# Up projections of three layers as seven block products instead of eight, with block sums of the weights on GpSimd

### What does this kernel compute?

```python
# layer 1: 1024 -> 4096 -> 1024, 512 tokens
f_lat = squared_relu_mlp(modulate(h_lat, sh_f_l, sc_f_l), ff_w1[i], ff_w2[i])
...
# layers 2 and 3: 1024 -> 2 * 2816 = 5632, then 2816 -> 1024
def conv_ffn(h, w_up, w_conv, b_conv, w_down):
    u = dwconv_centred(h @ w_up, w_conv, b_conv)
    g, v = jnp.split(u, 2, axis=-1)
    return (jax.nn.silu(g) * v) @ w_down
```

### Which lines change?

Layers 1, 2 and 3 make their up projection in pairs of output blocks. For a pair, the weights are seen as 2 x 2 blocks (two halves of the 1024 inputs, two output blocks of 128 channels), and the turned tokens as 2 x 2 blocks (two halves of the inputs, two halves of the tokens). The product is then made from seven block products P1 to P7 and sums of blocks, in place of eight. Each block product is 4 matmuls over 256 tokens (layers 1 and 3) or 384 (layer 2).

A ring tile is now one pair (256 channels, 1 MB, the first half of a slot). GpSimd writes four sums of its blocks, each 128 x 512, into the second half of the slot. VectorE makes four block sums of the tokens, once in each stage. ScalarE copies P1 out of PSUM, and VectorE makes the four quarters of the result with seven additions for each pair, each of which adds one PSUM bank to a quarter in SBUF. The filter of layers 2 and 3 reads its row from SBUF, and the filter of a pair's second row is put between the second and the third addition of the next pair. At the start of a stage P1 and P2 of the first two pairs, which need no sums, are made ahead. Layer 0 is left as it was.

```diff
+        PAIRS = {1: 16, 2: NF2, 3: NF2}
+        PAIRS_ORDER = [L for L in layers if L in PAIRS]
...
+            def pairs(w, n):
+
+                wv = w.rearrange("(k p) n -> p k n", p=128)
+                with sp.Fori(0, n // 2, 1) as i:
+                    for s in range(2):
+                        load(ring(state["t"] % 2, 8, 256), wv[:, :, bass.ds(i * 512 + s * 256, 256)], i, 2)
+                state["t"] += n - 2
...
+                    pairs(d["ff_w1"][L] if L < 2 else d["w_ffn_up_2"][L - 2], PAIRS[L])
...
+        def token_sums(L):
+
+            n = 64 * tiles_of(L)[0]
+            x = 16384 if L == 1 else 18432
+            return [big(x + i * 4 * n, 4, n) for i in range(3)]
+
+        def weight_blocks(slot):
+
+            w = RING[:, slot, 0:2048].rearrange("p (k n) -> p k n", k=8)
+            lo, hi, one, two = slice(0, 4), slice(4, 8), slice(0, 128), slice(128, 256)
+            return w[:, lo, one], w[:, hi, one], w[:, lo, two], w[:, hi, two]
+
+        def weight_sums(slot):
+
+            return [RING[:, slot, 2048 + 512 * i:2560 + 512 * i].rearrange("p (k n) -> p k n", k=4) for i in range(4)]
+
+        def pair_rows(L, p):
+
+            if L == 1:
+                return hidden(1)[:, 2 * p:2 * p + 2, :]
+            if L == 3:
+                return big(21504 + p % 2 * 1024, 2, LAT)
+            if p % 2 == 0:
+                return big(23040, 2, TOK)
+            return GATE[:, 0].rearrange("p l n -> p (l n)")[:, 0:2 * TOK].rearrange("p (a n) -> p a n", a=2)
+
+        def quarters(L, p):
+
+            r, n = pair_rows(L, p), 64 * tiles_of(L)[0]
+            return r[:, 0, 0:n], r[:, 0, n:2 * n], r[:, 1, 0:n], r[:, 1, n:2 * n]
+
+        def product_banks(L, p):
+
+            return ((0, 2, 3), (1, 4, 5))[p % 2] if tiles_of(L)[0] == NT else ((4, 0, 1), (5, 2, 3))[p % 2]
...
+            def paired_up(L, old):
+
+                t0, ntok, n0 = T0[L, "up"], tiles_of(L)[0], pairs_before(L)
+                n = 64 * ntok
+                lo, hi = slice(0, 4), slice(4, 8)
+                b11, b21, b22, t1 = UT[:, lo, 0:n], UT[:, hi, 0:n], UT[:, hi, n:2 * n], UT[:, lo, n:2 * n]
+                t2, t3, t4 = token_sums(L)
+                settled[:] = []
+
+                def product(bank_, a, b):
+                    for k in range(4):
+                        m = mm(bank(bank_, n), a[:, k, :], b[:, k, :], start=k == 0, stop=k == 3)
+                    return m
+
+                def done(m):
+                    m.then_inc(S("products_done"), 1)
+
+                def one(p):
+                    ba, _, _ = product_banks(L, p)
+                    a11, _, _, _ = weight_blocks(weights(t0 + p))
+                    if p >= 2:
+                        pe.wait_ge(S("quarters_taken"), 7 * (n0 + p - 2) + 5)
+                    else:
+                        half_freed(old, ba)
+                        seen(L, "f", ntok // 2 - 1)
+                    done(product(ba, a11, b11))
+
+                def two(p):
+                    ba, _, _ = product_banks(L, p)
+                    _, a12, _, _ = weight_blocks(weights(t0 + p))
+                    pe.wait_ge(S("first_product_taken"), n0 + p + 1)
+                    done(product(ba, a12, b21))
+
+                def six_and_five(p):
+                    _, bb, bc = product_banks(L, p)
+                    s1, s2, _, _ = weight_sums((t0 + p) % 2)
+                    pe.wait_ge(S("weight_sums"), 4 * (n0 + p + 1))
+                    if p == 0:
+                        pe.wait_ge(S("token_sums_ready"), PAIRS_ORDER.index(L) + 1)
+                    if p >= 2:
+                        pe.wait_ge(S("quarters_taken"), 7 * (n0 + p - 1))
+                    else:
+                        half_freed(old, bb)
+                        half_freed(old, bc)
+                    done(product(bb, s2, t2))
+                    done(product(bc, s1, t1))
+
+                def seven_three_four(p):
+                    ba, bb, _ = product_banks(L, p)
+                    _, _, _, a22 = weight_blocks((t0 + p) % 2)
+                    _, _, s3, s4 = weight_sums((t0 + p) % 2)
+                    pe.wait_ge(S("quarters_taken"), 7 * (n0 + p) + 1)
+                    done(product(bb, s3, t3))
+                    pe.wait_ge(S("quarters_taken"), 7 * (n0 + p) + 3)
+                    done(product(ba, s4, b22))
+                    pe.wait_ge(S("quarters_taken"), 7 * (n0 + p) + 4)
+                    used(product(bb, a22, t4))
...
+                one(0)
+                two(0)
+                turn_tokens(L, "f", ntok - 1)
+                one(1)
+                two(1)
+                for p in range(2):
+                    six_and_five(p)
+                    seven_three_four(p)
+                for p in range(2, PAIRS[L]):
+                    one(p)
+                    six_and_five(p)
+                    two(p)
+                    seven_three_four(p)
...
+                def sums_of_tokens(t):
+
+                    f, freed = turned[L, "f", t + ntok // 2]
+                    dve.wait_ge(f.free, freed)
+                    x = slice(t * 128, t * 128 + 128)
+                    y = slice(n + t * 128, n + t * 128 + 128)
+                    step(V.tensor_tensor(t3[:, :, x], UT[:, hi, y], UT[:, lo, y], ALU.subtract))
+                    step(V.tensor_tensor(UT[:, lo, y], UT[:, lo, y], UT[:, lo, x], ALU.subtract))
+                    step(V.tensor_tensor(t2[:, :, x], UT[:, hi, y], UT[:, lo, y], ALU.subtract))
+                    step(V.tensor_tensor(t4[:, :, x], UT[:, hi, x], t2[:, :, x], ALU.subtract))
+
+                taken = {"n": 7 * n0}
+
+                def take(ins):
+
+                    taken["n"] += 1
+                    ins.then_inc(S("quarters_taken"), 1)
+                    dve.wait_ge(S("quarters_taken"), taken["n"])
+
+                def produced(p, name):
+
+                    dve.wait_ge(S("products_done"), products_done(L, p, name))
+
+                def convolved(p, c):
+
+                    j = 2 * p + c
+                    row, y = pair_rows(L, p)[:, c, :], CONV_Y[:, j % 2, :]
+                    if 2 <= j < NF2 + 2:
+                        dve.wait_ge(S("gates_done"), NF2 * second.index(L) + j - 1)
+                    w = lambda a: CONV_W2[:, a, j:j + 1]
+                    step(V.tensor_scalar(y[:, 0:2 * n], row, w(1), w(3), ALU.mult, ALU.add))
+                    for a, b in ends:
+                        step(V.scalar_tensor_tensor(y[:, a + 1:b], row[:, a:b - 1], w(0), y[:, a + 1:b], ALU.mult, ALU.add))
+                    for a, b in ends:
+                        step(V.scalar_tensor_tensor(y[:, a:b - 1], row[:, a + 1:b], w(2), y[:, a:b - 1], ALU.mult, ALU.add))
+                    if c:
+                        post("rows_convolved")
+                    if j < NF2:
+                        post("channels_convolved")
+                    else:
+                        h = hid[:, j - NF2, 0:2 * n]
+                        step(V.tensor_tensor(h, h, y[:, 0:2 * n], ALU.mult))
+
+                for t in range(ntok // 2 - 1):
+                    sums_of_tokens(t)
+                sums_of_tokens(ntok // 2 - 1)
+                post("token_sums_ready")
+                for p in range(PAIRS[L]):
+                    ba, bb, bc = product_banks(L, p)
+                    q11, q12, q21, q22 = quarters(L, p)
+                    dve.wait_ge(S("first_product_taken"), n0 + p + 1)
+                    produced(p, "P6")
+                    take(V.tensor_tensor(q21, q12, bank(bb, n), ALU.add))
+                    produced(p, "P5")
+                    take(V.tensor_tensor(q22, q21, bank(bc, n), ALU.add))
+                    if L >= 2 and p:
+                        convolved(p - 1, 1)
+                    produced(p, "P2")
+                    take(V.tensor_tensor(q11, q12, bank(ba, n), ALU.add))
+                    produced(p, "P7")
+                    take(V.tensor_tensor(q21, q21, bank(bb, n), ALU.add))
+                    produced(p, "P3")
+                    take(V.tensor_tensor(q12, q22, bank(ba, n), ALU.add))
+                    take(V.tensor_tensor(q22, q21, bank(bc, n), ALU.add))
+                    dve.wait_ge(wused, t0 + p + 1)
+                    take(V.tensor_tensor(q21, q21, bank(bb, n), ALU.add))
+                    if L >= 2:
+                        convolved(p, 0)
+                if L < 2:
+                    return
+                convolved(PAIRS[L] - 1, 1)
                 post("hidden_ready")
                 post("conv_vectors_used")
...
+            def first_product(L, p):
+
+                n, (ba, _, _) = 64 * tiles_of(L)[0], product_banks(L, p)
+                _, q12, _, _ = quarters(L, p)
+                if L >= 2 and p >= 2:
+                    act.wait_ge(S("rows_convolved"), NF2 * second.index(L) + p - 1)
+                act.wait_ge(S("products_done"), products_done(L, p, "P1"))
+                A(q12, bank(ba, n), ACT.Copy).then_inc(S("first_product_taken"), 1)
...
```

(134 more changed lines are left out.)

### Where does the old version spend its time?

How to read it: one execution, slowest core, us unless ns; L and a number is a source line. 1 busy time by engine, 2 the same in 40 slices (tenths; PEclk the granted TensorE clock), 3 DMA queues, 4 the chain that set the end, 5 groups by cost and what they waited for, 6 DMA issues and landing times.

```text
span 4389.7 us, 42528 instructions
## 1 busy us (share of the span) xinstructions
PE 4177.5 (95%) x17536; PEld 2314.1 (53%) x17536; DVE 1342.2 (31%) x2168; ACT 795.3 (18%) x1521; POOL 240.2 (5%) x228
## 2 busy tenths in 40 slices
PE   7998999999999999999999987799999999999999
PEld 6675555544455555554446445555555444754444
DVE  0353300001266555310003038523343015423421
ACT  1265211100112221121002113220000011520000
POOL 1000000000012342200000000000000000000000
PEclk8999999999999999999999998899999999999999
DMA  4254111111122222322223013311111112012222
GB/s 174 106 193 155 48 58 48 48 58 39 43 69 95 87 68 76 117 87 76 77 77 105 19 41 122 110 39 58 57 38 48 53 59 74 1 40 77 77 77 72
DMA packets 161675, 325.33 MB, mean 74 GB/s; under 512 B 3666, under 2 KB 12184, under 8 KB 161376
## 3 DMA queue, kind: packets, MB, share of 16 engines
q1 hardware_dynamic: 155616, 302.00, 19.7%
q0 software_dynamic: 5888, 20.91, 1.5%
HBM read 320.74 MB, written 2.16 MB: 74 GB/s over the span
## 4 chain that ended last, share of the span: by engine, by line
PE 91%; DVE 4%; ACT 3%; issue 1%; DMA 1%; POOL 0%; DVEq 0%; ACTq 0%; SPq 0%
PE PS L910 26%; PE PS L865 24%; PE PS L867 6%; PE PS L824 5%; PE PS L887 3%; PE PS L1347 3%; PE PS L1361 2%; PE PS L738 2%; PE PS L1348 1%; PE PS L1508 1%; PE PS L1518 1%; PE PS L1042 1%; PE PS L1011 1%; PE PS L1199 1%; PE PS L1237 1%
## 5 line engine op out<-in xcount | busy, mean ns | idle before, releaser
L865 PE MATMUL PS<-UT,RING 128*128 128x512 f32 x2432 | 1150.6, 592 | 1.0 <-ACT BIG L2478 1.0
L910 PE MATMUL PS<-RING,BIG 128*128 128x512 f32 x2352 | 1022.6, 596 | 13.7 <-issue 9.9
L910 PEld LDWEIGHTS PS<-RING,BIG 128*128 128x128 f32 x2352 | 447.8, 191 | 572.0 <-issue 564.4
L865 PEld LDWEIGHTS PS<-UT,RING 128*128 128x128 f32 x2432 | 461.7, 190 | 305.8 <-issue 271.2
L1662 DVE TENSOR_TENSOR RES_TMP<-PS,GATE 128x512 f32<-128x512 f32 x80 | 55.3, 692 | 1621.1 <-PE PS L910 1548.9
L867 PEld LDWEIGHTS PS<-UT,RING 128*128 128x128 f32 x1296 | 246.2, 190 | 310.1 <-issue 310.1
L867 PE MATMUL PS<-UT,RING 128*128 128x256 f32 x1296 | 385.5, 379 | 0.0
L824 PE MATMUL PS<-UT,RING 128*128 128x256 f32 (+2 forms) x960 | 225.1, 396 | 2.3 <-ACTq L2253 2.3
L2182 DVE TENSOR_SCALAR BIG<-PS,GB 128x768 f32<-128x768 f32 (+1 forms) x88 | 83.0, 943 | 455.0 <-PE PS L867 244.7
L824 PEld LDWEIGHTS PS<-UT,RING 128*128 128x128 f32 x960 | 172.7, 191 | 50.3 <-issue 32.1
L910 PE MATMUL PS<-RING,UT 128*128 128x512 f32 x320 | 140.8, 599 | 16.9 <-DVEq L1575 15.2
(11 more groups left out here) (355 smaller groups left out, 3929.9 us busy)
## 6 DMA issues: line engine op xcount, KB each, us to landing
RING<-w_mod_dram SPq DMA_DIRECT2D x48, 2048.0 KB, 8.1
RING<-ff_w_dram SPq DMA_DIRECT2D x32, 2048.0 KB, 7.8
RING<-w_ffn_up_dram SPq DMA_DIRECT2D x22, 2048.0 KB, 7.9
RING<-ssm_w_in_dram SPq DMA_DIRECT2D x8, 2048.0 KB, 7.8
RING<-w_ffn_down_dram SPq DMA_DIRECT2D x8, 1536.0 KB, 6.6
RING<-w_ffn_down_dram SPq DMA_DIRECT2D x8, 1280.0 KB, 6.1
RING<-ssm_w_out_dram SPq DMA_DIRECT2D x4, 2048.0 KB, 7.9
RING<-w_even_in_dram SPq DMA_DIRECT2D x4, 2048.0 KB, 8.1
```

The costliest lines, as they stand in the source:

```text
L865: m = mm(PS[:, x:x + LAT], a, UT[:, k, 0:LAT], start=k == 0, stop=k == KD - 1)
L910: m = mm(bank(t), inp[:, kk, t * 128:(t + 1) * 128], w[:, k, :], start=kk == 0, stop=kk == kn - 1)
```

### How fast was the old version?

| | us |
|---|---|
| median of 3 runs (4375.2 to 4382.29) | 4382.08 |
| the profiled execution's own time | 4391.48 |
| span of its profile | 4389.7 |
| TensorE (PE) busy | 4177.5 (95%) |
| VectorE (DVE) busy | 1342.2 (31%) |
| ScalarE (ACT) busy | 795.3 (18%) |
| GpSimd (POOL) busy | 240.2 (5%) |
| granted TensorE clock, mean | 0.977 |
| load of a 2 MB ring tile of up weights, issue to landing | 7.9 |
| load of a 512 KB ring tile (layer 1's mixer) | 4.0 |
| VectorE addition with an operand in PSUM, 128 x 256 | 0.432 |

### Faster or slower?

The kernel now needs 1.3% more time.

| | before | after |
|---|---|---|
| time, median, us | 4382.18 | 4440.64 (4436.55 to 4443.37) |
| span of the profile, us | 4389.7 | 4437.8 |
| TensorE (PE) busy, us | 4177.5 | 4112.8 |
| VectorE (DVE) / GpSimd (POOL) busy, us | 1342.2 / 240.2 | 1625.2 / 568.3 |
| granted clock, mean | 0.977 | 0.968 |

The kernel became slower: ratio 1.0134, 95% interval 1.0116 to 1.0151. TensorE has less to do than before, and still the span is longer.

What follows compares the result with a forecast made beforehand. It took TensorE to set the pace in the three stages, busy for 978.9 of 989.05 us. From 4382 us it took off 132 for fewer products and added 45 for stalls, starts and tails: 4295 us, range 4265 to 4340.

Steps and rivals of the forecast that it cites:

- the allowance of 20 us for stalls between the additions: Up projections of layers 2 and 3: one filtered row lies between two additions TensorE needs; 20 us in all.
- the filter times beside it: VectorE's filter of two rows, old time per pair: 5.4 us and 8.1 us, beside seven block additions.
- its way to the other side: Load plus sums, or VectorE slowed by GpSimd, stretch sixty pairs by 4 us each: about 4515 us; slower 0.07.
- 856 us, as forecast: Products in three stages: sixteen pairs 193 us, twenty-two wide ones 397, twenty-two narrow ones 266.
- 5.3 were assumed: Weight load of 1 MB, put at 5.3 us between the table's 4.0 for 512 KB and 7.9 for 2 MB.
- the 25 given for the starts and the longer tails: Stage starts lose cover, as most products need sums or tokens awaiting the last tile: 25 us with longer tails.
- not 132: Saving in the three stages from replacing 222.6, 459.9 and 306.5 us by narrower products: about 132 us.

Runs made afterwards that it cites:

- the run with both edits: Changed kernel with most of GpSimd's weight sums left out and the second row's filter placed behind the fourth addition: 4301.45 us, ratio 0.9819 to before.

### Why was the prediction wrong?

It gave 4295 us (4265 to 4340), faster at 0.90. The kernel takes 4440.6 us, 1.3% more than before.

**The main cause.** GpSimd's block sums of the weights fall together with VectorE's filter of a pair's second row. While both read two operands from SBUF, the filter's step of 511 columns takes 1.63 us instead of 0.75. One of TensorE's products waits for an addition that stands behind this filter, up to 3.8 us in a pair of layer 3; these waits are 89.7 us in all. With most of GpSimd's additions left out, and all waits kept, the kernel took 4327.8 us: 113 us less, and faster than before. With the same additions merely begun later it took 4333.2 us. With nothing changed but the filter's place, behind TensorE's hand-offs, it took 4310.2 us. With the filter reading PSUM instead of SBUF beside a busy GpSimd, the steps took 0.75 us and the kernel 4348.9 us.

**The step that failed** was the allowance of 20 us for stalls between the additions. No working was given for it, and the filter times beside it came from the kernel before, where GpSimd stood still in these stages (at most 1.05 us busy in a stage). Measured, these stalls with what they bring cost 135 us in the three stages. The prediction had put VectorE slowed by GpSimd into its way to the other side, and had quoted 0.69 and 1.29 us for one and the same kind of sum, but left it out of the sum and gave slower 0.07. Its price for that rival, 4 us in each of sixty pairs and 4515 us, was too high: TensorE waited in 42 pairs, 2.1 us on average.

The trace before could have said more. The 1.29 us are a mean of 16 additions: six took 0.69 us, with GpSimd at rest, and ten took 1.64 us, and each of these ten began while GpSimd was adding. One of either kind:

```profile
1323.42 2.97 POOL L2755 TENSOR_TENSOR GB<-GB,BIG 128x512 f32<-128x512 f32 x2
1325.30 1.64 DVE L2154 TENSOR_TENSOR BIG<-BIG 128x512 f32<-128x512 f32 x1
...
1353.57 1.28 POOL L2755 TENSOR_TENSOR GB<-GB,BIG 128x512 f32<-128x512 f32 x1
...
1355.42 0.69 DVE L2154 TENSOR_TENSOR BIG<-BIG 128x512 f32<-128x512 f32 x1
```

What should have been asked next is when the sums run: they start when the load lands, about 5 us after a slot comes free, and that is during the product P2 of the next pair, just before the filter on the path. Their meeting is not chance but set by the schedule: TensorE waited in every one of the 42 pairs that have a filter between their additions.

**Where it was right.** TensorE's time goes with the columns: a piece of 256 columns took 0.216 us after as before. The 60 pairs without waits are 16 x 12.1 + 22 x 18.0 + 22 x 12.1 = 856 us, as forecast. The load of 1 MB took 5.0 us in layers 2 and 3 and 5.3 in layer 1 (5.3 were assumed), and weights or sums that come late cost almost nothing (4.2 us of waits on GpSimd). The stalls by the filter's place alone are 23 us, shown by moving the filter with most of the sums left out (929.4 to 906.1 us in the three stages); 20 were allowed.

**The sum as measured**, in the three stages: 856 us of products, 23 for the filter's place, 112 for GpSimd's sums (1041.1 - 929.4), and 50 as the remainder, for starts, ends and what else stands still. This is 1041 us, where the prediction's terms give 856 + 20 + 25 = 901. The split of the 135 us depends on the order of the two edits: with the filter moved behind the additions first, leaving most of the sums out was worth only 6 us more. A second, smaller miss is the remainder, 50 us against the 25 given for the starts and the longer tails. Before, 13 us of the 989 were not products (976 us by the same times of a piece), and the prediction counted them as saved: from the products alone the saving is 120 us and not 132. Of the 50, read from the run with both edits, 16 are waits for ScalarE's copy of P1 in the first two pairs of a stage, and 21 are idle time at the three ends, before the down projection, while the rows of the last pair are finished; the other 13 are not taken apart. In the profiled executions the whole span grew by 48 us and the three stages by 52; the medians differ by 58 us, and single executions of the kernel before range from 4375 to 4391 us.

**What the clock adds.** Part of the 112 us is not waiting: 74 us are shorter waits on the third addition, and 34 us are time in which TensorE was busy. In layer 3 it ran the same matmuls in 303.4 us at a granted clock of 0.91, and in 275.5 us at 0.98 with most of the sums left out: 28 of that layer's 78 us. After waits of 3.5 us and more, eight pieces that take 1.89 us elsewhere took 3.0 to 3.8. In the pair where this was read from the trace, TensorE stood idle for 3.55 us, the granted clock was 0.51 for the next eight pieces (1.2 GHz, the lower of its two levels), and 1.00 after them. The wait is paid a second time in slower matmuls.

**Why the three layers differ.** Layer 1 has no filter, and won 11 us. To the sums layer 2 lost 29 us and layer 3 78: the waits on the third addition were about 1.0 and 1.8 us in the two halves of layer 2, and 2.2 and 3.6 us in those of layer 3. The likely reason, which no run tested, is that layer 2 has 18.0 us of products in a pair against 12.1, so that the slowed filter hides better behind them.

The Trainium skill, page "SBUF — State Buffer", section "Who interferes with whom", states that a VectorE instruction with two inputs in SBUF contends with a GpSimd instruction that reads SBUF. The same section of the Trainium skill states that one with at most one SBUF input, outside the two-port modes, does not contend, and it calls the shared pair of ports an exclusive lock. The traces agree: beside the same sums the filter's step took 1.63 us with both operands in SBUF and 0.75 us with one of them in PSUM. In one pair of layer 3 the two engines' operations end strictly in turn, VectorE's 0.55 us after GpSimd's and GpSimd's 1.12 us after VectorE's, each time. The same section of the Trainium skill counts `tensor_scalar` among the operations that can enter a two-port mode and so can contend. The traces agree here too: with its one tensor in SBUF, 512 columns took 0.55 us alone and 0.92 to 1.5 us beside GpSimd.

### What carries over to other kernels?

Work given to an idle engine is not free because that engine was idle: ask which operations of VectorE will run at the same moment, whether both have their operands in SBUF, and whether anything on the critical path stands behind them. An operation between two hand-offs to TensorE should be moved behind the hand-offs when nothing waits for its result: here two moved lines turned 1.3% slower into 1.6% faster. And take stalls from the durations that the new neighbours allow, at the moment at which they meet, not from those of the kernel before. Where a group's mean lies between two prices, look at its single operations: here the mean of 1.29 us hid 0.69 and 1.64 us, and with them the answer.

### What did the runs show of the hardware?

- GpSimd and VectorE, each with a row of operations on two SBUF operands, take turns (their ends alternate, 0.55 and 1.12 us apart): GpSimd's sum of 128 x 512 went from 1.27 to 1.59 us, VectorE's step of 128 x 511 from 0.75 to 1.63 us.
- An addition of VectorE with one operand in PSUM is untouched: 0.42 us for 256 columns, with GpSimd at work and without.
- `tensor_scalar` on 512 float32 columns took 0.55 us from SBUF and 0.81 us from PSUM, on 768 columns 0.68 and 1.08 us: the 256 columns more cost half as much from SBUF. The faster form is the one that GpSimd holds up (0.92 to 1.5 us).
- After TensorE had stood idle for 3.55 us, its next eight pieces ran at a granted clock of 0.51 and took 3.46 us instead of 1.89.
